# Hybrid attention, S5 and PEER block: the softmax scale on ScalarE, and fetched rows dealt out differently

### What does this kernel compute?

```python
h = concatenate([meta, x, pad])                  # 16 meta tokens + 512 frames, width 1024
hn = rmsnorm(h)
q, k, v, f, u, gate = split(hn @ w_in)
p   = softmax(mask(q k^T / 8 + cum_t - cum_s))   # 8 heads x 64, blocks of 128 queries
att = p @ v
y   = Re(C scan(Abar, Bbar u)) + D u             # S5: 32 groups, 64 complex states each
merged = g0 * (att @ w_att) + g1 * ((z @ w_val) * sigmoid(z @ w_gg))   # z = gelu(y)
h = h + merged @ w_out
hn = rmsnorm(h)                                  # PEER, 8 heads, 16 experts of 16384 each
idx, gate = product_key_topk(hn @ w_query, sub_keys)
h = h + sum_k gate_k * gelu(expert_u[idx_k] . hn) * expert_v[idx_k]
out = rmsnorm(h)[16:]
```

### What was edited?

In the loop of 16 steps VectorE still takes the reciprocal of the row sum, but the multiplication of the probabilities by it is now a ScalarE activation (Copy with a scale), behind the copy of the step's gate tile; this holds in both halves. The rows done before the last loop are 6 + 16 x 2 + 8 x 1 + 16 = 62 instead of 6 + 16 x 1 + 8 x 2 + 32 = 70, so the last loop has 450 instead of 442. The call that does 8 rows ahead of each of the two output tiles now reaches the limit with the second of them, so `rows_to(EARLY)` behind the mixer has none left.

```diff
-ROWS_BEFORE_LOOP, ROWS_PER_STEP, ROWS_PER_MERGE, ROWS_BEFORE_QUERY = 6, 1, 2, 32
+ROWS_BEFORE_LOOP, ROWS_PER_STEP, ROWS_PER_MERGE, ROWS_BEFORE_QUERY = 6, 2, 1, 16
 EARLY = ROWS_BEFORE_LOOP + NT * ROWS_PER_STEP + DC * ROWS_PER_MERGE + ROWS_BEFORE_QUERY
 LATE = ROWS - EARLY
...
-        rowmax_ready, prob_ready = sem("rowmax_ready"), sem("prob_ready")
+        rowmax_ready, rinv_ready, prob_ready = sem("rowmax_ready"), sem("rinv_ready"), sem("prob_ready")
...
                         evac(("gate", hf, i - 1), gates[:, i - 1, :], (0, HALF))
+                    if i < NT:
+                        j, h = heads[hf][i]
+                        n = META + (j + 1) * P
+                        ac.wait_ge(rinv_ready, j * HEADS + h + 1)
+                        ac.activation(prob[:, h % 2, 0:n], prob[:, h % 2, 0:n], ACT.Copy,
+                                      scale=rinv[:, h % 2:h % 2 + 1]).then_inc(prob_ready, 1)
...
                     drained(dve, name)
-                    chain(dve.reciprocal(rinv[:, k:k + 1], rowsum[:, k:k + 1]))
-                    dve.tensor_scalar(prob[:, k, 0:n], prob[:, k, 0:n], rinv[:, k:k + 1], None, ALU.mult).then_inc(prob_ready, 1)
+                    dve.reciprocal(rinv[:, k:k + 1], rowsum[:, k:k + 1]).then_inc(rinv_ready, 1)
```

### What does the profiler show before the change?

How to read it: one execution, slowest core, us unless ns; L and a number is a source line. 1 busy time by engine, 2 the same in 40 slices (tenths; PEclk the granted TensorE clock), 3 DMA queues, 4 the chain that set the end, 5 groups by cost and what they waited for, 6 DMA issues and landing times.

```text
span 1759.1 us, 20536 instructions
## 1 busy us (share of the span) xinstructions
PE 1632.8 (93%) x6606; PEld 1166.5 (66%) x6606; DVE 1192.8 (68%) x2646; ACT 324.5 (18%) x751; POOL 903.4 (51%) x1129
## 2 busy tenths in 40 slices
PE   7989999998999888888799999999999999999996
PEld 6568876885777657777456666665666666666663
DVE  4377522887875678989866666666566666666766
ACT  4133311212333111178200000001000000000001
POOL 6976400686765466800564544444554454544443
PEclk9989999999999999999899999999999999999998
DMA  6312263446435986300799999999999999999997
GB/s 230 108 61 73 73 215 121 151 143 224 129 120 169 400 293 250 108 0 0 269 398 407 405 409 409 409 409 394 390 397 410 409 409 409 409 407 409 409 409 286
DMA packets 139100, 489.48 MB, mean 278 GB/s; under 512 B 16496, under 2 KB 17008, under 8 KB 138880
## 3 DMA queue, kind: packets, MB, share of 16 engines
q0 software_dynamic: 73728, 268.47, 39.2%
q1 hardware_dynamic: 65280, 219.85, 34.0%
HBM read 483.53 MB, written 4.72 MB: 278 GB/s over the span
## 4 chain that ended last, share of the span: by engine, by line
DMA 43%; PE 25%; DVE 13%; POOL 11%; issue 5%; ACT 3%; DVEq 0%; SPq 0%; POOLq 0%; ACTq 0%
DMA ring<-in_expert_v,chosen 25%; DMA ring<-in_expert_rows,chosen 14%; PE pair L697 7%; PE pair L709 4%; POOL ring L663 4%; DVE ring L1367 3%; PE pair L971 2%; DVE ring L1364 2%; PE pair L958 2%; DMA temp<-in_expert_v 2%; PE pair L887 2%; DVE temp L1577 2%; PE pair L743 1%; PE pair L789 1%; PE pair L766 1%
## 5 line engine op out<-in xcount | busy, mean ns | idle before, releaser
L958 PE MATMUL pair<-temp,hnT 128*128 128x512 f32 x984 | 448.3, 599 | 20.0 <-DVE hnT L1243 15.5
L663 POOL DMA_INDIRECT ring<-in_expert_rows,chosen x256 | 286.6, 1120 | 335.3 <-DVE ring L1364 296.2
L1367 DVE SCALAR_TENSOR_TENSOR ring<-ring,chosen 128x1024 f32<-128x1024 f32 x256 | 329.0, 1285 | 157.7 <-DMA ring<-in_expert_v,chosen 156.1
L949 PE MATMUL pair<-hnT,temp 128*128 128x256 f32 x1904 | 430.4, 379 | 0.0
L949 PEld LDWEIGHTS pair<-hnT,temp 128*128 128x128 f32 x1904 | 361.8, 190 | 100.0 <-issue 56.4
L1364 DVE SCALAR_TENSOR_TENSOR ring<-ring 128x1024 f32<-128x1024 f32 x256 | 318.2, 1255 | 137.9 <-DMA ring<-in_expert_rows,chosen 137.2
L663 POOL DMA_INDIRECT ring<-in_expert_v,chosen x256 | 260.0, 1016 | 265.0 <-DVE ring L1367 240.3
L958 PEld LDWEIGHTS pair<-temp,hnT 128*128 128x128 f32 x984 | 185.8, 192 | 216.0 <-issue 205.2
L1217 ACT ACTIVATE hnT<-pair 128x256 f32<-128x256 f32 x119 | 45.5, 384 | 804.2 <-PE pair L949 804.1
L697 PE MATMUL pair<-hnT,gate_all 128*128 128x256 f32 x656 | 152.1, 390 | 1.4 <-issue 1.4
L697 PEld LDWEIGHTS pair<-hnT,gate_all 128*128 128x128 f32 x656 | 126.9, 197 | 19.0 <-issue 1.7
(11 more groups left out here) (287 smaller groups left out, 2011.2 us busy)
## 6 DMA issues: line engine op xcount, KB each, us to landing
temp<-in_expert_v SPq DMA_DIRECT2D x128, 512.0 KB, 6.8
temp<-in_expert_u SPq DMA_DIRECT2D x119, 512.0 KB, 6.8
gate_all<-in_w_query SPq DMA_DIRECT2D x27, 512.0 KB, 3.6
ring<-in_w_g SPq DMA_DIRECT2D x16, 512.0 KB, 3.5
gate_all<-in_w_g SPq DMA_DIRECT2D x11, 512.0 KB, 3.5
gate_all<-in_expert_u SPq DMA_DIRECT2D x9, 512.0 KB, 3.5
ring<-in_w_u SPq DMA_DIRECT2D x8, 512.0 KB, 4.2
ring<-in_w_out SPq DMA_DIRECT2D x8, 512.0 KB, 4.5
```

Of the source, the lines that this page charges most:

```text
L663: pool.indirect_dma_start(out=gathered[:, g % SLOTS, :], out_offset=None, in_=(expert_rows, expert_v_rows)[part], in_offset=bass.IndirectO ...
L949: mm = pe.matmul(u_out[n % 2], u_in[:, n % 2, c * P:(c + 1) * P], hnT[:, c, FIRST[1]:L], start=(c == 0), stop=(c == DC - 1))
L958: mm = pe.matmul(pairs[i][:, b * 512:(b + 1) * 512], weighed[n][:, i * P:(i + 1) * P], v_in[:, n % 2, b * 512:(b + 1) * 512], start=False, ...
L1367: dve.scalar_tensor_tensor(out=fin, in0=slot, scalar=wsel[:, at:at + 1], in1=fin, op0=ALU.mult, op1=ALU.add).then_inc(row_done, 1)
```

### How long did it take before?

| | before |
|---|---|
| median of 3 runs | 1759.27 us (1756.52 to 1762.42) |
| profiled execution, its time / its span | 1760.75 us / 1759.1 us |
| busy: TensorE / VectorE / ScalarE / GpSimd | 93% / 68% / 18% / 51% |
| chain that ended last: DMA / TensorE / VectorE / GpSimd | 43% / 25% / 13% / 11% |

### What was predicted before the run?

The prediction took TensorE to bound both 16-step loops, weight waits the branch stage, trailing rows then TensorE's queries the top-k, and DMA the last loop. Terms 4 - 5 - 11.5 + 10.4 = -2 us gave 1757 us, range 1746 to 1768.

### Faster or slower?

About level: a run takes 0.41% less time than it did.

The changed kernel takes 1753.86 us (median of 20 runs, 1749.63 to 1757.45) against 1760.21 us for the kernel before in as many runs: a ratio of 0.9959, 95% interval 0.9949 to 0.9968. That is 6.4 us less.

The account below looks back on a forecast made before the run.

Parts of the forecast that it names:

- Second loop: TensorE-bound loop: VectorE's second row nearly eats its 1.4 us wait per step, GpSimd's load its 1.9 us; +4 us.
- Branch stage: Between second loop and output: chain waits for weights of 9.40 and 12.09 us; eight fewer rows land weights sooner, -5 us.
- Top-k: Search for top-k lists: without 16 trailing rows VectorE starts about 17 us earlier, lookahead products move along; -11.5 us.
- The forecast's 712 us for the last scores: In top-k: TensorE's 3.9 us per list lets the last scores come no earlier than about 712, against 723.21 before.
- Last loop: Loop over the remaining rows: 8 more fall here, DMA saturated at 404 GB/s, 4.19 MB is +10.4 us.
- ScalarE and the first loop: ScalarE idle 1.99 us before the Exp, so the scale fits; first loop TensorE-bound too, 0.
- The forecast's slower case: GpSimd and VectorE set the second loop's pace, +9 us; branch stage gives back only 2 us: about 1767 us.

Follow-up runs that it names:

- the sixth: The changed kernel with 8 more rows ahead of the lists and ScalarE's square sum of the first finished tile one step later: 1743.52 us, ratio 0.9891.

### Why was the prediction right, and which terms were mis-sized?

The forecast was 1757 us, 1746 to 1768: a change of -2 us, within 0.3%, with chances of 0.39 for faster, 0.36 for within 0.3% and 0.25 for slower. 1753.86 us lies in the range, and the gain, 0.41% (0.32 to 0.51%), is clear of 0.3%. The range is 22 us wide: five of the six other kernels tried lie in it as well (1747.6 to 1761.0 us; the sixth took 1743.5), so the time alone says little about the terms.

The main cause of the gain is the largest gain of the forecast: 16 fetched rows no longer stand between the second half's mixer and its top-k lists. That stretch fell from 81.6 to 68.3 us; with the 16 rows put back alone it was 83.1 us, and with 8 of them put back it stayed at 67.7 us. It is a net gain because the second loop, with the scale off VectorE, took 16 more rows for little, so that only 8 went to the last loop, where rows are dear. Moving those rows to the last loop would not pay by itself: with the 16 rows put back and 16 fewer in the last loop, the lists took 14.8 us more than in the changed kernel and the last loop 20.8 us less, and the whole took 1747.59 us in one run, beside 1764.12 us for the kernel before.

- **Second loop, forecast +4 us, measured +0.4 us in the pair of profiles (0.4 to 3.3 us in five kernels that share this loop).** The loads that the forecast put on the engines were about right: VectorE was busy for 0.95 us more per step (113.7 us in the loop before, 128.8 after; forecast 1.0) and GpSimd for 1.5 us (101.4 and 126.1; forecast 1.8). Mis-sized was the delay drawn from them. The loads fitted into waits: VectorE's wait for the attention scores fell from 17.9 to 6.9 us in 120 us, GpSimd's 26.8 us of waiting vanished, and TensorE's wait for the probabilities rose only from 6.8 to 7.9 us. ScalarE's part was needed for that: with the rows moved and the scale left on VectorE the loop took 155.1 us instead of 143.5, and the whole 1760.98 us, beside 1762.39 us for the kernel before.
- **Branch stage, forecast -5 us, measured -2.5 us in the pair of profiles (-0.1 to -2.5 us over five kernels with one row per branch step).** The step that failed is the reading of two pieces of the chain of work that ended last, 9.40 and 12.09 us, as waits for weights. They are transfers in flight, beside which TensorE was busy for 7.12 and 7.99 us; it waited 1.8 and 2.2 us for these two weights. Its waits for weights in the stage summed to 9.9 us before and 6.3 us after, so there was less to win. And half the rows is not half the fetches, since GpSimd fetches six rows ahead: 15 fetches were issued in the stage before, 11 after. That fewer rows here saved time at all is not shown: with only the scale moved and two rows per branch step the stage took 55.6 us, within the 53.6 to 56.0 us of the five. What is shown is the price of two rows behind the fuller loop: 60.5 us, with 18 fetches.
- **Top-k, forecast -11.5 us, measured -14.9 us (lists -13.3, lookahead -1.6).** The limit was the right one: TensorE's queries, 3.9 us per list. The forecast's 712 us for the last scores is fifteen such gaps behind the first, but in the order of the products one pair of scores follows without a query between, so the last scores began at 708.9 us. The lookahead products also ran at a granted clock of 1.00 instead of 0.95, as TensorE no longer stood still ahead of them.
- **Last loop, forecast +10.4 us for 8 rows at 404 GB/s, measured +6.9 us.** DMA is the limit, as forecast, but the loop deals its rows out over 128 steps, and where a step's share ends moves with the count. With 442 rows one step ends exactly on row 256, where ScalarE takes the square sum of the finished tile ahead of the Gelu (the activation) that VectorE needs; VectorE stood for 4.59 us, no buffer came free, and DMA dropped to 394 GB/s over 100 us. With 450 rows that step ends two rows later and the wait was 0.51 us. With the square sum moved by one step the loop of 442 rows took 888.9 us; against that the 450 rows (898.4 us) cost 9.5 us more, near the forecast.
- **ScalarE and the first loop, forecast no effect.** The first loop began 0.5 us later and ended 0.8 us later, and the 0.62 us scale fitted into ScalarE's idle time.

Three of the four larger terms erred towards a slower kernel (by 3.6, 3.4 and 3.5 us), the branch stage the other way by 2.5 us: their sum, -2 us, became -10.1 us in the pair of profiles, and the whole was 8.8 us less there and 6.4 us by the medians. The forecast's slower case, +9 us in the second loop and -2 us in the branch stage with the other terms as they stand, sums to about 1765 us and not 1767.

### What carries over to other kernels?

Work that fits anywhere has a price at each place, and the price is not per piece: here 8 rows were free in a 10.7 us gap before the first scores and the next 8 cost 15.4 us, while a row cost 0.2 to 0.4 us (3.0 to 5.9 us for 16, against the loop with only the scale moved) in a loop with slack on two engines and about 1.3 us (20.8 us for 16) where DMA is saturated. Before believing a chain's long DMA piece, look at how long the consumer was idle for it: here 1.8 us for a piece of 9.40. And when a count changes, check where the step limits fall: one that lands exactly on a hand-over can cost as much as several of the pieces.

### What did the runs show of the hardware?

- VectorE's row operation (two operands in the on-chip memory) took 1.22 us alone and 1.21 us when a GpSimd multiply of 128x256 began during it; the multiply then took 1.14 instead of 0.73 us. A row that began during a multiply took 1.74 us, and the multiply that began during that row 1.72 us. The Trainium skill ("SBUF — State Buffer", section "SBUF: two separate sides") has VectorE and GpSimd share a port pair that one of them holds for a whole instruction while the other blocks, an operation with two such inputs included. The trace agrees in that it is the later of the two that takes longer (by 0.41, 0.53 and 0.99 us in that step), while the first row keeps its 1.2 us.
- A change of ScalarE's function at the hand-over of tiles cost two table loads of 1.28 us each, 2.56 of the 4.59 us for which VectorE stood. The Trainium skill ("ScalarE: Activation LUTs", section "What ACT_TABLE_LOAD costs") gives 1283 ns for one load; the trace agrees.
